# Stick-breaking attention with queries in partitions: sigmoids and a scan in place of a log, a triangular matmul and an exp

**Trace summary.** How to read it: one execution, slowest core, us unless ns; L and a number is a source line. 1 busy time by engine, 2 the same in 40 slices (tenths; PEclk the granted TensorE clock), 3 DMA queues, 4 the chain that set the end, 5 groups by cost and what they waited for, 6 DMA issues and landing times.

```text
span 2502.0 us, 37967 instructions
## 1 busy us (share of the span) xinstructions
PE 2446.0 (98%) x15346; PEld 2105.8 (84%) x15346; DVE 1080.0 (43%) x1682; ACT 867.3 (35%) x1317; POOL 916.6 (37%) x382
## 2 busy tenths in 40 slices
PE   7999998999999999999999999999999999999999
PEld 6887787999999998787998988776666888888887
DVE  3894533464352522222572526443465335522222
ACT  4323423432221334544332222543444333322222
POOL 3321123344444442111454444532223554444443
PEclk9999999999999999999999999998999999999999
DMA  4121112222222221110223222321122332232222
GB/s 166 68 68 35 53 54 91 68 92 94 101 84 84 101 102 56 35 51 18 85 101 101 86 99 91 111 73 49 68 68 70 116 103 99 101 101 101 101 89 96
DMA packets 33997, 208.23 MB, mean 83 GB/s; under 512 B 3770, under 2 KB 7124, under 8 KB 9816
## 3 DMA queue, kind: packets, MB, share of 16 engines
q1 hardware_dynamic: 29552, 202.00, 23.7%
q10 hardware_dynamic: 4328, 4.54, 0.6%
HBM read 204.40 MB, written 2.12 MB: 83 GB/s over the span
## 4 chain that ended last, share of the span: by engine, by line
issue 61%; POOL 22%; PE 15%; POOLq 1%; DMA 0%; ACT 0%; ACTq 0%; DVE 0%; DVEq 0%
POOL wl L2426 22%; PE ps L389 13%; PE ps L342 1%; PE ps L326 1%; DMA arena<-in_extra 0%; POOLq L2425 0%; POOLq L2430 0%; PE ps L782 0%; DMA scratch<-arena 0%; ACT Hh L505 0%; ACT arena L510 0%; ACTq L747 0%; ACT wh L427 0%; PE ps L485 0%; DVE X L460 0%
## 5 line engine op out<-in xcount | busy, mean ns | idle before, releaser
L2426 POOL TENSOR_TENSOR wl<-raw,wh 128x1024 fp32r<-128x1024 f32 x376 | 916.3, 2440 | 1568.8 <-ACT wh L427 1568.7
L427 ACT ACTIVATE wh<-raw 128x1024 fp32r<-128x1024 f32 x376 | 395.1, 1054 | 798.7 <-PE ps L389 506.6
L389 PE MATMUL ps<-Hh,wl 128*128 128x264 f32 (+2 forms) x1736 | 480.6, 325 | 0.0
L389 PE MATMUL ps<-Hl,wh 128*128 128x264 f32 (+2 forms) x1736 | 480.6, 325 | 0.0
L389 PE MATMUL ps<-Hh,wh 128*128 128x264 f32 (+2 forms) x1736 | 480.5, 325 | 0.0
L389 PEld LDWEIGHTS ps<-Hh,wh 128*128 128x128 f32 x1736 | 291.8, 188 | 28.3
L389 PEld LDWEIGHTS ps<-Hh,wl 128*128 128x128 f32 x1736 | 291.1, 188 | 27.9
L389 PEld LDWEIGHTS ps<-Hl,wh 128*128 128x128 f32 x1736 | 291.0, 188 | 27.4
L342 PE MATMUL ps<-Hh,wh 128*128 128x264 f32 (+1 forms) x1056 | 284.2, 333 | 3.2 <-DVE arena L361 2.9
L342 PE MATMUL ps<-Hl,wh 128*128 128x264 f32 (+1 forms) x1056 | 259.2, 309 | 0.0
L342 PE MATMUL ps<-Hh,wl 128*128 128x264 f32 (+1 forms) x1056 | 258.9, 309 | 0.0
(11 more groups left out here) (256 smaller groups left out, 2907.2 us busy)
## 6 DMA issues: line engine op xcount, KB each, us to landing
raw<-in_w_all SPq DMA_DIRECT2D x188, 1024.0 KB, 4.8
X<-in_xT SPq DMA_DIRECT2D x4, 528.0 KB, 9.6
arena<-scratch ACTq DMA_DIRECT2D x2, 1024.0 KB
arena<-in_extra ACTq DMA_DIRECT2D x2, 528.0 KB
out<-X SPq DMA_DIRECT2D x1, 1024.0 KB, 4.2
out<-X SPq DMA_DIRECT2D x4, 256.0 KB, 2.0
arena<-in_extra ACTq DMA_DIRECT2D x2, 264.0 KB
cst<-in_consts SPq DMA_DIRECT2D x1, 448.0 KB, 11.2
```

Source lines behind the costliest of these rows:

```text
L389: mm = pe.matmul(ps[:, 2 * j + h + bank, 0:c1 - c0], w[:, j, k, :], moving(x, blk, c0, c1), start=(at == 0 and part == 0), stop=(at == len ...
L427: act.activation(wh[:, j], raw[:, j // 2, :, P * (j % 2):P * (j % 2) + P], ACT.Copy).then_inc(hi_split, 1)
L2426: pool.tensor_tensor(wl[:, j], raw[:, j // 2, :, P * (j % 2):P * (j % 2) + P], wh[:, j].bitcast(F32), ALU.subtract).then_inc(split_ready[j ...
```

**Starting point.**

| | before |
|---|---|
| median of 3 runs | 2506.62 us (2503.68 to 2507.01) |
| profiled execution | 2503.78 us, its span 2502.0 us |
| TensorE busy | 2446.0 us, 98% |
| VectorE busy | 1080.0 us, 43% |
| ScalarE busy | 867.3 us, 35% |
| GpSimd busy | 916.6 us, 37% |
| granted TensorE clock, mean | 0.993 |

**Task.**

```python
def odd_mixer(h, w_in, w_out):
    Bsz, L, _ = h.shape
    q, k, v = jnp.split(h @ w_in, 3, axis=-1)
    heads = lambda t: t.reshape(Bsz, L, C_HEADS, C_HEAD_DIM)      # 16 heads of 64
    return stick_breaking(heads(q), heads(k), heads(v)).reshape(Bsz, L, C_W) @ w_out
```

**Modification.** Scores now lie with queries in partitions and keys, in reversed order, in columns; there are three steps for each pair (432, 400 and 528 columns for each head). ScalarE takes sigmoid(z) and sigmoid(-z) (`keep`, `rest`). VectorE runs a scan along the columns: the running product of `rest`, started by a table that holds a single one in each row (`stickstart`), which also keeps the part above the diagonal at zero. VectorE multiplies `keep` by it. TensorE turns the result by 128x128 transposes, 30 for each pair, into the PSUM bank of the scores, ScalarE copies it to SBUF, and the matmul with V follows. The log, the exp, the triangular matmuls and the mask matmuls are gone. The order of the projections between the steps is new as well. Cut to its core:

```diff
-        def stick_cum(pe, d, m):
-            ...
-                    mm = add("ntri", s, c0)
-                    for s2 in ((s + 1, s + 2) if x == 0 else (s + 1,)):
-                        if s2 <= 4 and max(c0, P * s2) < c1:
-                            mm = add("nones", s2, max(c0, P * s2))
+        def stick_turn(pe, d, m):
+            ...
+            for at, *cols_ in STEP_EXTRA[x]:
+                for hh in range(2):
+                    pe.transpose(ps[:, A_BANK, cols_[hh]:cols_[hh] + P], a[:, hh * w + at:hh * w + at + P], ident)
+            for slot, at in enumerate(STEP_SLOTS[x]):
+                for hh in range(2):
+                    mm = pe.transpose(ps[:, bank + hh, P * slot:P * slot + P], a[:, hh * w + at:hh * w + at + P], ident)
...
+        STEP_AV = [[(1, [(2, 0), (3, 1), (4, 2)]), (0, [(3, 3), (4, "e0")]), (-1, [(4, "e1")])],
+                   [(2, [(1, 0), (2, 1), (3, 2), (4, 3)])], [(3, [(0, 0), (1, 1), (2, 2), (3, 3), (4, "e0")])]]
...
+        STICK_FILL = [(2, 2), (2, 4), (4, 2)]
...
+            stick_z(pe, 0)
+            fill(2)
+            for n in range(STEPS + 1):
+                one, two = STICK_FILL[n % 3] if n <= 20 else [(1, 1), (1, 1), (1, 0), (0, 4)][n - 21]
+                fill(one)
+                if n:
+                    stick_turn(pe, d, n - 1)
+                fill(two)
+                if n:
+                    stick_av(pe, d, n - 1)
+                if n + 1 < STEPS:
+                    stick_z(pe, n + 1)
...
-                    acts.by(act.activation(e, ps[:, bank:bank + 2, 0:w], ACT.Abs))
-                    acts.by(act.activation(e, e, ACT.Exp, scale=-1.0))
-                    sig["z_log"].by(act.activation(e, e, ACT.Ln, bias=1.0))
...
-                    sig["a_exp"].by(act.activation(d["A"][:, m % 2, :, 0:w], ps[:, bank:bank + 2, 0:w], ACT.Exp))
+                    for out, sign, at in ((d["keep"], 1.0, 0), (d["rest"], -1.0, 1)):
+                        ins = act.activation(by_head(out[x], x, at)[:, :, 0:w], ps[:, bank:bank + 2, 0:w], ACT.Sigmoid,
+                                             scale=sign)
...
+                    sig["a_copied"].by(act.activation(d["AT"], ps[:, bank:bank + 2, :], ACT.Copy))
...
-                    sig["l_made"].by(v.scalar_tensor_tensor(
-                        out=L[:, :, STEP_L[x]:STEP_L[x] + w], in0=ps[:, bank:bank + 2, 0:w], scalar=0.0,
-                        in1=d["E"][:, n % 2, :, 0:w], op0=ALU.max, op1=ALU.add))
...
+                    for hh in range(2):
+                        for at, k, first in STEP_SCANS[x]:
+                            r = rest[:, hh * w + at:hh * w + at + k]
+                            dve.by(v.tensor_tensor_scan(r, r, d["start"][:, first:first + k], 0.0, ALU.mult, ALU.add))
...
+                    sig["a_made"].by(v.tensor_tensor(keep[:, 0:2 * w], keep[:, 0:2 * w], rest[:, 0:2 * w], ALU.mult))
```

More of the change, by code:

```diff
@@ L148, in lay_extra @@
     at = 0
-    for name, cols in (("flip", 128), ("cap", 128), ("blockones", 128), ("ntri", 128), ("nones", 128), ("rot", 128),
+    for name, cols in (("flip", 128), ("cap", 128), ("blockones", 128), ("stickstart", 544), ("rot", 128),
                        ("cos", 528), ("sin", 528), ("decay", 4 * 528), ("selneg", 512), ("onehot1", 384),
-                       ("onehot2", 384), ("stickmask", 288), ("sele1", 256), ("sele2", 256), ("selu", 4)):
+                       ("onehot2", 384), ("sele1", 256), ("sele2", 256), ("selu", 4)):
         EXTRA[name] = (at, cols)
@@ L256, in program @@
             "g_conv", "g_silu", "prod_hi", "cv_tmp", "cv_hi", "cv_lo", "idx", "idx_relu", "idx_added", "z_made",
[L257 to L264, removed]
+            "e_made", "oT_hi", "oT_lo", "rot_made", "rot_done", "ret_s", "ret_a", "ret_o", "ret_var", "ret_std",
+            "hn_sq", "hn_sum", "hn_std", "hn_done", "v_made", "v_copied", "tb_made", "tb_copied", "tb_lo", "idx_dup",
+            "idx_dup_read", "p_scores", "p_lo", "p_logits", "p_exp", "p_scaled", "p_turned", "p_copied", "p_av",
+            "p_hi", "row_log", "row_scan", "bc_made", "bc_copied", "m_w", "m_wd", "m_s", "m_a", "m_o", "m_ss",
+            "m_std", "mg_sum", "mg_hi", "memset_done", "stage_dve", "o_used", "row_done", "gain_both", "rs_first",
+            "rs_mean", "rs_second", "gate_act", "row_bias", "out_gate", "u_made", "u_read", "mo_exp", "m_sq",
+            "e_read", "m_h", "m_hi", "m_y", "m_lo", "ret_t", "ret_sum", "ret_sq", "ret_hi", "ret_y", "ret_lo",
+            "mo_den", "mo_done", "m_den", "m_rd", "a_made", "lead_lo", "a_turned", "a_copied", "s_made", "lead_hi")}
         turn_done = [signal(f"turn_done{q}") for q in range(2)]
@@ L1506, in b_out_pe @@
             pe_units(pe, st, T1, y, blocks=(4, 5, 6, 7, 0, 1, 2, 3), start=1)
+        PAIRS = 8
+        STEPS = 3 * PAIRS
+        TOK = [META + P * t for t in range(4)]
+        STEP_Z = [[(TOK[1], 256, 272, 0), (TOK[0], 384, 144, 272), (META - LEAD, 512, 16, 416)],
+                  [(TOK[2], 128, 400, 0), (TOK[3], 512, 16, 400)], [(TOK[3], 0, 512, 0)]]
+        STEP_COLS = [432, 400, 512]
+        STEP_WIDTH = [432, 400, 528]
+        STEP_SCANS = [[(0, 272, 0), (272, 144, 0), (416, 16, T1)], [(0, 400, 0)], [(0, 528, 0)]]
+        STEP_SLOTS = [[0, 128, 256, 272], [0, 128, 256, 384], [0, 128, 256, 384]]
+        STEP_EXTRA = [[(400, 0, 128), (416, 256, 380)], [], [(512, 0, 128)]]
+        EXTRA_COLS = [384, 0, 256]
+        STEP_AV = [[(1, [(2, 0), (3, 1), (4, 2)]), (0, [(3, 3), (4, "e0")]), (-1, [(4, "e1")])],
+                   [(2, [(1, 0), (2, 1), (3, 2), (4, 3)])], [(3, [(0, 0), (1, 1), (2, 2), (3, 3), (4, "e0")])]]
+        CQK = PLAN["c_qk"]
+        UB = 2 * unit(CQK, 0)[0]
+        Z_BANK = [(UB + 2) % 8, (UB + 4) % 8]
+        A_BANK = (UB + 6) % 8
+        assert unit(PLAN["c_out"], 0)[0] * 2 == UB
         def stick_views():
@@ L1511, in stick_views, with by_head, o_sums, lead_cols @@
             V = cut(5 * 1024, t=5)
[L1512 to L1532, removed]
+            start = cut(T1 + META)
+            vT = Cut(cut.at)(8 * T1, b=8)
+            keep, rest = [], []
+            for w in STEP_WIDTH:
+                keep.append(cut(2 * w + 112))
+                rest.append(cut(1 + 2 * w))
+            AT, AX = cut(2 * 512, h=2), cut(384)
+            return dict(V=V, start=start, vT=vT, keep=keep, rest=rest, AT=AT, AX=AX)
+        def by_head(ap, x, at=0):
+            w = STEP_WIDTH[x]
+            return ap[:, at:at + 2 * w].rearrange("p (h n) -> p h n", h=2)
+        def o_sums(rows, c0, c1):
+            return ps[rows, A_BANK, 508 + c0:508 + c1] if c1 <= LEAD else ps[rows, A_BANK + 1, c0 - LEAD:c1 - LEAD]
+        def lead_cols(y, b):
+            return YBLK[T1](y)[:, b, META - LEAD:META]
+        def rest_cols(y, b):
+            return YBLK[T1](y)[:, b, META:T1]
         def stick_qk(b):
@@ L1548, in out_group @@
                 pe.wait_ge(acc_free[j], n - 1)
+                if b == 0 and i == 0:
+                    last, filled = unit(CQK, 2 * PAIRS - 1)
+                    pe.wait_ge(acc_free[last], filled)
             if i == 0:
@@ L1554, in out_group, with stick_z @@
                 mm.then_inc(unit_done[j], 1)
-        def stick_z(pe, d, n):
-            b, x = n // 4, n % 4
+        def stick_z(pe, n):
+            b, x = n // 3, n % 3
             q, k = stick_qk(b)
             bank = Z_BANK[n % 2]
-            if n >= 2:
-                pe.wait_ge(sig["a_exp"].sem, n - 1)
             if x == 0:
@@ L1565, in stick_z @@
                 pe.wait_ge(acc_free[before], filled)
[L1566 to L1571, removed]
+            for tok, key, w, at in STEP_Z[x]:
                 for hh in range(2):
                     r = slice(64 * hh, 64 * hh + 64)
-                    mm = pe.matmul(ps[0:R, bank + hh, at:at + c1 - c0], k[r, P * s:P * s + R], q[r, c0:c1],
-                                   start=STEP_MASK[x] is None, stop=True, skip_group_check=True)
+                    mm = pe.matmul(ps[:, bank + hh, at:at + w], q[r, tok:tok + P], k[r, key:key + w],
+                                   start=True, stop=True, skip_group_check=True)
@@ L1576, in stick_z @@
             sig["z_made"].by(mm)
-        def stick_cum(pe, d, m):
[L1580 to L1591, removed]
-                    mm = add("ntri", s, c0)
-                    for s2 in ((s + 1, s + 2) if x == 0 else (s + 1,)):
-                        if s2 <= 4 and max(c0, P * s2) < c1:
-                            mm = add("nones", s2, max(c0, P * s2))
-            sig["cum"].by(mm)
+        def stick_turn(pe, d, m):
+            x, bank = m % 3, Z_BANK[m % 2]
+            w, a = STEP_WIDTH[x], d["keep"][x]
+            pe.wait_ge(sig["a_made"].sem, m + 1)
+            if x == 2:
+                pe.wait_ge(sig["lead_lo"].sem, m // 3 + 1)
+            for at, *cols_ in STEP_EXTRA[x]:
[4 more added lines that the diff above has]
+                    mm = pe.transpose(ps[:, bank + hh, P * slot:P * slot + P], a[:, hh * w + at:hh * w + at + P], ident)
```

(162 more changed lines are left out.)

**Outcome.** The edit saved 1.5% of the run time.

| | before | after |
|---|---|---|
| median | 2505.15 us (4 runs, 2496.45 to 2507.01) | 2464.09 us (4 runs, 2461.46 to 2464.90) |
| span of the profiled execution | 2502.0 us | 2462.1 us |
| TensorE busy | 2446.0 us | 2395.1 us |
| VectorE busy | 1080.0 us | 1127.3 us |
| ScalarE busy | 867.3 us | 844.1 us |

The ratio is 0.9845, 95% interval 0.9829 to 0.986: 41 us faster.

A forecast was written before the change was run, and what follows sets the result against it. TensorE was taken to bound the attention loop: 87.1 us removed, some 31 of transposes and 8.8 of matmul with V added, about 47 less; 42 after overlap, 36 after 6 of stalls, giving 2470.5 us, between 2460 and 2492.

The forecast's parts named there:

- the 36: Whole kernel: the net gain in us forecast after 6 us off for stalls, leading to 2470.5 us.
- What leaves TensorE's program is gained.: Attention loop: TensorE is the bound, so the removed 87.1 us (sums 76.0, masks 11.1) are gained if other engines keep up.
- The transposes take some 31 us.: TensorE in the loop: 240 added transposes, priced from eight in 1.04 us, take some 31 us.
- The matmul with V costs 8.8 us more.: TensorE in the loop: going from 1360 to 1796 columns of each head raises it from 27.4 to 36.2 us.
- Groups overlap, so 5 of 47 us are lost.: TensorE's work in the loop falls by about 47 us; as groups overlap at their ends, 42 are counted.
- Stalls take 6 us back: scans or products that meet GpSimd, and a thin last pair.: Loop: late scans or products beside GpSimd and few projections to fill the last pair take 6 us off the gain.
- VectorE has some 12 us of work in a pair of 23, ScalarE 13.: Each pair of heads: VectorE, with 6.5 us of scans and about 3.5 for products and evacuations, and ScalarE both have room.
- The way to end slower: every scan as slow as one beside GpSimd.: Loop: scans and products at 2.91 us for 512 columns need 31 us of VectorE per pair; about 2527 us; slower's chance 0.08.

**Why the kernel became faster, and where the prediction missed.**

The main cause: the attention loop of the odd layer is as long as TensorE's list of work, and the change replaced 87.1 us of that list (cumulative sums by triangular matmuls 76.0, masks 11.1) by 32.7 us of transposes. TensorE's busy time in the loop fell from 226.59 to 178.74 us, 47.9 less; 8.9 us came back as idle time, and the loop became 39.0 us shorter. The kernel's median fell from 2505.15 to 2464.09 us. The new order of the projections had next to nothing to win there, as the old loop had 0.41 us of idle time. That the way from a score through ScalarE and VectorE to its weight does not set the new loop is shown by VectorE's product done twice: 28.5 us more on that way made the time from the loop to the third layer 2.7 us longer.

The prediction was 2470.5, in a range of 2460 to 2492. Of the 6.4 us by which it was high, 3.0 lie in the loop (39.0 us gained, 36 forecast); most of the rest lies in what the 36 were taken from, a median of 2506.62 where the profiled execution took 2503.78. The nearness in the loop is partly luck: the cost of the matmul with V was put 5.9 us too high, and the stalls 2.9, the transposes 1.7 and the projections 1.5 too low.

- *What leaves TensorE's program is gained.* This held nearly whole. With the cumulative sums of the old kernel nearly all left out, TensorE's group lost 57.1 us and the time from the loop to the third layer 52.8; with its mask matmuls left out, 11.1 and 8.6. With each transpose of the new kernel done twice, the group grew by 26.2 us and that time by 24.0. The kernels' medians moved by 55.6, 10.0 and 21.6; in the profiled executions of these three a later stretch of unchanged code was 2.3 to 2.9 us shorter, which swells the first two and shrinks the last.

- *The transposes take some 31 us.* They took 32.7. The price came from eight in a row (1.04 us), not from the 273 ns that each one lasts. The Trainium skill, "TensorE: Matmul & The Clock Gate", section "PE-mode transpose", gives about 275 ns for a 128x128 transpose in one kernel's context, of bf16; this trace agrees for the duration of one in float32, 273 ns.

- *The matmul with V costs 8.8 us more.* This term was mis-sized: it cost 2.9 more (27.6 us in the old trace's whole loop, 30.5 in the new). The prediction scaled the group's busy time by columns, 1360 to 1796. The group's time is not in proportion to columns: the old kernel's four stretches of a pair took 0.67, 0.67, 1.25 and 0.90 us, the 1.25 us one made of 16 short instructions, and the new kernel's three take 1.39, 1.10 and 1.32. That the short pieces and the end of each stretch account for it is read from these rows, not tested alone. The scores, taken as unchanged, fell by 1.6 us (28.0 to 26.4).

- *Groups overlap, so 5 of 47 us are lost.* The size was near: the groups' own changes add to 53.1 us (87.1 - 32.7 - 2.9 + 1.6), the engine's busy time fell by 47.9. Of the 5.2 us between, 1.5 are the projections, whose rows grew from 156.1 to 157.6, though the prediction took them as unchanged; the rest is overlap. With the right term for V the work would have come out 47 to 48, and the forecast about 6 us lower.

- *Stalls take 6 us back: scans or products that meet GpSimd, and a thin last pair.* The sum of 6 was near the 8.9 us of idle time that came, but by luck, as the first cause was wrong. One product in six of the eight pairs did meet GpSimd and took 2.17 us for 0.98, without any wait of TensorE on it. Six pairs instead waited 0.84 us each for the low part of the finished sums, because ScalarE split the next weights (1.06 us) before it read those sums; with the two swapped, 5.0 us of waiting went, no other wait took its place, and the kernel took 2457.03 us (3.8 us less from the loop to the third layer, and 3.9 less in the later stretch of unchanged code). The last pair did cost, 2.1 us for the sums and 1.8 for copies; that its thin filling is the reason was not tested alone.

- *VectorE has some 12 us of work in a pair of 23, ScalarE 13.* A pair takes 23.35 us, with 12.8 us on VectorE and 11.5 on ScalarE. The scans cost 51.7 us for eight pairs, 6.5 in a pair as forecast; the products cost 33.5, or 4.2 in a pair for the forecast's 3.5, as six of them were held up. With the product done twice, 28.5 us more of VectorE's work, TensorE waited 2.1 us more, all in the last pair, and the kernel took 2464.14 us, against 2463.01 for the changed kernel on the same chip.

- *The way to end slower: every scan as slow as one beside GpSimd.* That slow scan (2.91 us for 512 columns, where one beside an idle GpSimd took 1.22) reads as one wait and not as a rate: it began 0.57 us into a GpSimd pass of 2.41 us and ended 1.07 us after it. The prediction multiplied a wait by columns. In the new loop no scan met GpSimd, and the products that did were held once each.

**What to carry to other kernels.**

Where the trace shows an engine without idle time and at full clock, price a rewrite by what it removes from and adds to that engine's list, from rows of the same shape in a row, and check by leaving one part out that busy time is work and not a hidden wait, and by adding work to another engine that the chain between them does not set the time. A term for many short matmuls is better counted in stretches than scaled by columns. After such a change look at the waits of the engine that was full: what now stops it can be only the order in which another engine does two things, here a 1.06 us weight split ahead of a 0.60 us read.

**What the runs showed of the hardware.**

VectorE's products of two SBUF operands and GpSimd's passes held each other up whole here, whichever came first. A product of 800 columns for both heads took 0.98 us alone and 2.16 us when it began at 1043.39 us, in a GpSimd pass that ended at 1044.70; it ended 0.85 us after that. With the products done twice, one began just before GpSimd and the pass took 3.29 us for 2.36:

```profile
1059.49 1.06 DVE L1759 TENSOR_TENSOR arena<-arena 128x864 f32<-128x864 f32 x1
1059.51 3.29 POOL L2438 TENSOR_TENSOR wl<-raw,wh 128x1024 fp32r<-128x1024 f32 x1 [14.21 <-ACT wh L427]
```

The Trainium skill, "SBUF — State Buffer", section "SBUF: two separate sides", states that the two engines share one pair of ports as an exclusive lock, which the first holds for its whole instruction; a VectorE operation with two SBUF inputs takes part in it beside a GpSimd operation that reads SBUF. This trace agrees, with the numbers above. VectorE's subtraction of the low part, which has one of its two inputs in PSUM, took 0.69 us from 1042.78 us on, inside the same GpSimd pass, and 0.69 us at 1133.93 with GpSimd idle.

A scan over 528 columns in 128 partitions takes 1.24 us and one over 16 takes 0.165, which is 2.1 ns for a column and 0.13 us for each scan.

The granted clock behind the loop was not the same in all kernels. From the third layer's first scan to its merge the code is the same, and the windows view has, for the changed kernel in its second trace and for the one with two products:

```profile
1604.70:1867.00 262.30, 251.25 (x1209) 167.72 (x1208) 131.74 (x361) 115.43 (x256) 64.49 (x27) 0.96 0.18 59
```

```profile
1608.50:1868.10 259.60, 248.54 (x1209) 165.94 (x1209) 131.74 (x362) 115.39 (x255) 64.52 (x27) 0.97 0.18 60
```

The kernel before and both traces of the changed kernel took 262.3 or 262.4 us there at 0.96; the five edited kernels took 258.5 to 260.1 at 0.97. So up to 4 us of a difference between kernels here lies in a stretch that the edit does not touch. At 1.00 the clock is at the upper of its two levels (1.2 and 2.4 GHz). In slices of 10 us, the clock there falls behind a wait of TensorE of 0.70 us for VectorE, and it stays low for different times: the next three slices have a mean of 0.66, 0.73 and 0.93 in the changed kernel's first trace, and 0.83, 1.00 and 1.00 in that of the kernel with the finished sums read first. This need not go with the kernel: thirteen executions of the kernel before on one chip ran from 2498.52 us, at a mean granted clock of 0.995, to 2506.99 us at 0.991. What sets it is open.
